# Half of a stage's weight loads asked for by ScalarE instead of SyncE, in a two-block transformer kernel

**Profile.** One profiled execution on the slowest core, in us unless ns is written; L12 is line 12 of the kernel. 1 busy time (PEld: TensorE's weight loads), 2 busy tenths in 40 slices (PEclk: granted clock), 3 DMA queues, 4 the chain that ended last, 5 costly groups with the idle time before them and its releaser, 6 DMA issues.

```text
span 1623.3 us, 29605 instructions
## 1 busy us (share of the span) xinstructions
PE 1582.8 (98%) x10378; PEld 1389.0 (86%) x10378; DVE 1230.7 (76%) x1816; ACT 770.6 (47%) x1065; POOL 30.5 (2%) x49
## 2 busy tenths in 40 slices
PE   6999999999999999999999999999999999999997
PEld 4788888778889988899899998888888888888886
DVE  7888788898988774789776767766777667776686
ACT  5545444444445553455455554445433553345442
POOL 0000000000001000000000000000000000000000
PEclk9999999999999999999999999999999999999998
DMA  8878877789977768633366756666699668966563
GB/s 313 295 275 294 302 287 277 281 313 329 330 283 217 233 243 294 251 105 105 105 196 194 219 181 192 183 185 189 184 275 277 189 189 257 279 200 188 174 188 109
DMA packets 94690, 372.53 MB, mean 229 GB/s; under 512 B 10032, under 2 KB 10560, under 8 KB 84112
## 3 DMA queue, kind: packets, MB, share of 16 engines
q1 hardware_dynamic: 88800, 333.87, 62.8%
q10 hardware_dynamic: 4608, 33.56, 5.7%
q0 software_dynamic: 1200, 4.02, 0.7%
HBM read 369.30 MB, written 2.10 MB: 229 GB/s over the span
## 4 chain that ended last, share of the span: by engine, by line
issue 72%; PE 24%; DVE 2%; DMA 0%; ACT 0%; POOL 0%; SPq 0%; POOLq 0%; DVEq 0%; ACTq 0%
PE G L442 6%; PE G L444 6%; PE G L443 6%; PE M L760 1%; PE S L747 1%; PE ADA L484 1%; DVE lo L1304 1%; PE S L734 1%; DMA ident<-ident_dram 0%; PE ADA L774 0%; PE S L735 0%; DVE t L1365 0%; DVE resid L1304 0%; PE M L696 0%; DVE actA L1339 0%
## 5 line engine op out<-in xcount | busy, mean ns | idle before, releaser
L910 ACT ACTIVATE hi<-raw 128x1024 fp32r<-128x1024 f32 x496 | 526.1, 1061 | 471.5 <-PE G L466 258.9
L1304 DVE TENSOR_TENSOR lo<-raw,hi 128x1024 fp32r<-128x1024 f32 x496 | 607.3, 1224 | 143.6 <-ACT hi L910 110.8
L465 PE MATMUL G<-actA,hi 128*128 128x512 f32 x1760 | 627.1, 397 | 2.8 <-DVE W L1304 2.8
L466 PE MATMUL G<-actA,lo 128*128 128x256 f32 x1760 | 497.7, 283 | 0.0
L465 PEld LDWEIGHTS G<-actA,hi 128*128 128x128 f32 x1760 | 331.3, 188 | 89.3 <-issue 11.7
L465 PE MATMUL G<-actB,hi 128*128 128x512 f32 x1024 | 358.7, 396 | 0.0
L466 PEld LDWEIGHTS G<-actA,lo 128*128 128x128 f32 x1760 | 331.7, 188 | 0.1
L466 PE MATMUL G<-actB,lo 128*128 128x256 f32 x1024 | 286.4, 280 | 0.0
L465 PEld LDWEIGHTS G<-actB,hi 128*128 128x128 f32 x1024 | 192.1, 188 | 45.6
L466 PEld LDWEIGHTS G<-actB,lo 128*128 128x128 f32 x1024 | 193.2, 189 | 0.0
L442 PE MATMUL G<-actA,hi 128*128 128x256 f32 (+1 forms) x576 | 166.2, 289 | 0.7 <-DVE actA L1339 0.7
(11 more groups left out here) (224 smaller groups left out, 1488.0 us busy)
## 6 DMA issues: line engine op xcount, KB each, us to landing
raw<-stream_dram SPq DMA_DIRECT2D x496, 512.0 KB, 4.3
ada_raw<-w_ada_dram SPq DMA_DIRECT2D x64, 1024.0 KB, 6.1
ada_raw<-w_ada_dram ACTq DMA_DIRECT2D x32, 1024.0 KB, 6.2
resid<-xT_dram SPq DMA_DIRECT2D x4, 512.0 KB, 5.7
ctx_tok<-ctx_tok_dram SPq DMA_DIRECT2D x1, 2048.0 KB, 9.5
W<-ctxT_dram POOLq DMA_DIRECT2D x16, 128.0 KB, 4.2
out_dram<-resid SPq DMA_DIRECT2D x3, 512.0 KB, 2.7
ada_raw<-pool_w_dram POOLq DMA_DIRECT2D x1, 1024.0 KB, 6.5
```

What stands on the lines that cost most here:

```text
L465: pe.matmul(bank[:], hi[:, slot, cols], x[:, k, 0:2 * T], start=(k == 0), stop=False, skip_group_check=True)
L466: m = pe.matmul(bank[:, 0:T], lo[:, slot, cols], x[:, k, 0:T], start=False, stop=(k == KT - 1), skip_group_check=True)
L910: return act.activation(dst, src, ACT.Copy)
L1304: return dve.tensor_tensor(dst, a, b, op)
```

**Timings so far.**

- time, median of 3 runs: 1635.21 us (1630.41 to 1635.43)
- profiled execution: time, span: 1625.25 us, 1623.3 us
- mean granted TensorE clock: 0.996
- PE busy: 1582.8 us (98%)
- DVE busy: 1230.7 us (76%)
- ACT busy: 770.6 us (47%)
- DMA traffic: 372.53 MB, mean 229 GB/s

**Task.**

```python
def first_block(x, norm_gain, w_in, conv_w, q_norm_gain, k_norm_gain, conv_out_gain, attn_out_gain, w_out):
    ...
        h = rms_norm(x, norm_gain[layer])
        proj = jnp.einsum('bsd,de->bse', h, w_in[layer])          # 2048 x 8192 weights
        h_conv, b_gate, c_gate, z_conv, q, k, v, z_attn = jnp.split(proj, split_points, axis=-1)
        y_conv = short_gated_conv(h_conv, b_gate, c_gate, conv_w[layer])
        y_conv = rms_norm(y_conv, conv_out_gain[layer]) * jax.nn.silu(z_conv)
        ...
        y_attn = moba_attention(q, k, v).transpose(0, 2, 1, 3).reshape(bsz, seq, D_ATTN)
        y_attn = rms_norm(y_attn, attn_out_gain[layer]) * jax.nn.silu(z_attn)
        y = jnp.concatenate([y_conv, y_attn], axis=-1)
        x = x + jnp.einsum('bse,ed->bsd', y, w_out[layer])

def ada_modulation(cond, w, b):
    m = jax.nn.silu(cond) @ w + b                                # 2048 x 12288 weights
    return jnp.split(m[..., None, :], N_MOD, axis=-1)
```

**Patch.** In units 0 to 62 SyncE no longer asks for the half `2u + 9`. ScalarE asks for it instead, on its own queue, in the next unit: right after the high copy of the even half `2u + 4` of unit `u` it waits until VectorE has taken `lo` of half `2u + 3` and asks for half `2u + 7` into that half's slot. The value of the wait is the one that SyncE used for the same half. From unit 63 on SyncE asks for both halves as before.

```diff
@@ -313,7 +313,8 @@
                 elif u == U_KV - 4:
                     ada_load(4 * KT + 1, 1, ada_taken, 2 * KT)
                 weight(2 * u % RING, 2 * u + 8)
-                weight((2 * u + 1) % RING, 2 * u + 9)
+                if u >= U_OUT1 - 1:
+                    weight((2 * u + 1) % RING, 2 * u + 9)
             e = 2
             for u in range(U_KV, U_OUT2):
                 for _ in range(SCALE_LOADS.get(u, 0)):
@@ -916,6 +917,14 @@
                 act.wait_ge(w_used, at.unit(j, 1 + half, 2))
                 copy(hi[:, slot], raw[:, slot]).then_inc(hi_done, 1)
                 own(hi_done)
+                if half == 0 and isinstance(at.i, int) and 0 < at.base + j < U_OUT1:
+                    odd_load(at.base + j)
+
+            def odd_load(u):
+
+                slot = (2 * u + 3) % RING
+                act.wait_ge(lo_done, 2 * u + 4)
+                act.dma_start(raw[:, slot, :], t_in["stream"][2 * u + 7]).then_inc(raw_full[slot], 16)
```

**Predicted.** TensorE was taken to bound the stage, busy 99.04 of 100 us. At best 2.8 us gained, 0 for ScalarE's issues, some 0 to 1 us lost: about 1 us faster, 1634 us, range 1627 to 1644 us.

**Effect.** Slower: a run takes 0.54% more time than it did.

The change makes the kernel slower: 1638.65 us (median of 6 runs, 1638.20 to 1643.54) against 1631.93 us (median of 6 runs of before). The ratio is 1.0054, 95% interval 1.0037 to 1.0071.

A forecast was written before the change was run, and what follows sets the result against it.

The forecast's parts named there:

- no change: Whole kernel: a time within 0.3% of the kernel before, given chance 0.60; faster 0.20, slower 0.20.
- 0 on the path: ScalarE: 63 added issues at 0.33 us, 21 us, mostly fall into idle time before it reads the bank, costing 0.
- the wait on the path of the weights: TensorE over the stage's 450 us: only 2.8 us in two places, ending on VectorE; at best all gained.
- the part of w_ada stands ahead of the odd half on ScalarE's queue: ScalarE's queue, one head unit: a 1 MB load issued at 206.95 us precedes the odd half, needed 7.7 us after its request.
- The rival named in the prediction: Odd halves late behind 31 1 MB loads, VectorE can't catch up, TensorE loses: about 1650 us; slower by over 0.3%: 0.20.
- a late half stays within the lead of the split: ScalarE's split runs up to three halves ahead, so a load 1.6 us late (9.3 - 7.7) is covered.
- The odd halves did leave SyncE's waits: SyncE: odd halves no longer queue behind its 104.9 us of waits for TensorE's ADA rows.
- Transfers got no faster: DMA queues: total traffic stays the same, 324 GB/s and 0.90 of the queues' time, so no faster transfers.

**Why the prediction was wrong.**

The prediction said 1634 us, about 1 us faster, as a change within 0.3%; measured were 1638.65 us and a ratio of 1.0054 (1.0037 to 1.0071). The time lies within its range of 1627 to 1644 us, but the direction is wrong, and so is "no change".

The main cause: the change put the wait and the request for the odd half into ScalarE's order of work ahead of two things on which VectorE depends, the copy of the TensorE bank and, in the fourth unit of each head or tile, the request for the 1 MB part of w_ada. With the same 63 requests and waits moved behind the bank copy and the part, on the same queue, the kernel took 1630.85 us against 1630.47 us of the kernel before, ratio 0.9995 (0.9984 to 1.0006): the whole loss comes from the place. Which way it takes from there to TensorE is shown only in part.

**The term that failed: "0 on the path" for ScalarE's issues.** The prediction counted 63 issues at 0.33 us, 21 us, into idle time of an engine that is busy for 42 us of 100. The share of busy time was the wrong thing to read. With only the wait and a request for 128 bytes added to ScalarE, and all weights left to SyncE, the kernel was slower by 0.27% (0.16 to 0.39%). What the sum left out is what stands behind each request in ScalarE's order. After the change VectorE waits longer for ScalarE's w_ada parts (8.3 us instead of 3.4), for its high copies (26.3 instead of 23.3) and for its bank copies (4.1 instead of 2.3): together 9.7 us, against the 9.9 us by which the stage ends later. TensorE's own waits rose from 8.4 to 15.4 us in total. The prediction had looked at 2.8 us of the 8.4, the wait on the path of the weights.

**The most visible new wait is not the costly one.** ScalarE's bank copies stood 14.9 us in 10 places behind the wait for `lo` and the request, in a group that does not exist before. In the second unit of tile 5 the copy started 1.91 us after its high copy instead of 0.50 us. But VectorE took that bank 2.97 us after the one before in both kernels, as it was busy with other work. In seven of the ten places, one in each of seven tiles, this distance did not change. VectorE's added waits for bank copies lie in the fourth unit, where two issues in a row (0.34 and 1.23 us in the longest case) stand ahead of the copy.

**The order of two requests was read in the wrong direction.** The prediction worried that the part of w_ada stands ahead of the odd half on ScalarE's queue and delays it. In the fourth unit of each head or tile it is the other way: the odd half stands ahead of the part. The part lands 6.2 us after its request in the median, and VectorE starts on it some 7.6 us after the request (444.43 to 452.06 us in tile 6 before), so there is little room. ScalarE can't go on until VectorE has used it, and so a late part also delays the next request and the splits behind it. VectorE's waits for the part rose from 3.4 us to 8.3 us. With nothing exchanged but these two requests in the fourth unit, the ratio was 1.0015 (0.9998 to 1.0031); by the medians, 1634.61 against 1630.47 us, it is 1.0025.

**The rival named in the prediction was not the mechanism.** It priced late odd halves at 1650 us. ScalarE's waits for raw halves fell from 27.3 us to 21.2 us, and the odd halves landed 4.1 us after their request in the median. The kernel that asks for them latest of all, behind the bank copy, has 33.1 us of such waits and loses nothing. On this point the claim that a late half stays within the lead of the split was right.

**When a transfer starts counts too, by what it starts with.** With SyncE asking for all halves, but for the odd one only at the moment at which the change asks, the kernel lost 0.25% (0.11 to 0.39%). In the fourth unit its request and that for the part went out at the same instant, 425.15 us in tile 5, and VectorE waited 8.7 us for parts. Since the kernel that asks later still, behind the bank copy, loses nothing, lateness by itself is not the reason; in that kernel the parts also land sooner, 5.0 us after the request in the median instead of 6.2 us before. That the reason is the collision with the part is argued from these numbers, and was not tried by itself; the added wait may also have held up SyncE's own requests for w_ada.

**How much belongs to each place.** With the odd request moved behind the bank copy in the fourth unit alone, 0.26% (0.11 to 0.41%) was left; with it moved in the other three units alone, 0.22% (0.06 to 0.39%); with it moved in all four, nothing. So neither place carries the loss alone, and by the centres each carries about half. How either half divides between ScalarE's order and transfers that start together stays open. In the other three units the late bank copies did not delay VectorE in the trace of the change. With only the fourth unit repaired VectorE waits 5.3 us for parts, all asked for in the first unit, and an odd half is asked for about 3 us after that part (408.31 and 411.29 us in tile 5).

**The small wait became larger through the clock.** In the profile before, a wait of 2.2 us was followed by a stretch at half the granted clock. After the change, a wait of 2.5 us around 477 us was followed by another, 0.50 of the clock, 1.2 GHz instead of 2.4 GHz, worth 1.7 us more. Over all runs the mean granted clock was 0.9923 with the change (6 runs) and 0.9940 in the kernel before (31 runs, taken with the experiments); as an estimate from these two, that is 0.0017 of 1635 us, 2.8 us. The prediction priced no such loss. The Trainium skill states the two levels in "TensorE: Matmul & The Clock Gate", "What's actually happening": the clock gate grants 1.2 or 2.4 GHz by how busy TensorE has been. The trace agrees with the two levels (0.50 and 1.00).

**What held.** The odd halves did leave SyncE's waits, and it was worth nothing: SyncE waited 176.7 us instead of 104.9 us at its next stop. Transfers got no faster: 297 GB/s from 30 to 480 us after, 303 GB/s before. The Trainium skill says so in "DMA: Bandwidth & Descriptors", "Issuing engines are not separate DMA queues": requests from several engines run on the same 16 DMA engines and save only the time to issue them. The trace agrees on the bandwidth, and here that time was moved to an engine where it cost more than it saved.

**What to carry to other kernels.**

Before a DMA request is moved to a compute engine, look at what stands right behind it in that engine's order and who waits for that; the busy share of the engine says nothing on it. Put the request and its wait behind the results that another engine is waiting for, and behind the request that is needed first. If a loss appears, move the request a few instructions down before giving the idea up: here that was worth the full 0.54%.

**What the runs showed of the hardware.**

The second of two requests in a row on ScalarE's queue takes longer to issue than one alone. Right after a 512 KB request, the issue of the 1 MB one took 0.45 us in the median of 16 places and up to 1.23 us; alone (before), or ahead of the 512 KB one, it took 0.33 to 0.34 us in all 31 places. In the reverse order it is the 512 KB request that took longer: 0.45 us in the median and up to 1.12 us. Behind a request of only 128 bytes the 1 MB one took 0.44 us in the median and up to 0.63 us, so in the median the size of the first does not matter.
